# Eight-wide candidate sums for the first expert batch, and a residual row summed inside PSUM

## The diff under test

For head pair 0, `first_route` takes the first eight experts from the 8x8 sums of the eight best keys on each side, before the second eight keys are looked for; the second eight experts come from the 16x16 sums afterwards, with the first eight cut out. `experts` gets a width. At the end, `x2` is put into PSUM bank 4 by two products with the identity ahead of the sum of the `v` rows, so ScalarE and VectorE read the row from PSUM directly, and the vector addition is gone; VectorE's product with the gain now waits for ScalarE's square sum.

```diff
-            act.wait_ge(fin_done, 1)
-            act.activation(g2b[:, 0:BANK], xr[:], ACT.Square, accum_out=ss2[:, 0:1]).then_inc(fss_done, 1)
+            act.wait_ge(peer_done, 1)
+            act.activation(g2b[:, 0:BANK], PS[:, 4, :], ACT.Square, accum_out=ss2[:, 0:1]).then_inc(fss_done, 1)
...
+                for h in range(2):
+                    rows = slice(h * OWN, (h + 1) * OWN)
+                    pe.matmul(PS[rows, 4, :], ident[rows, rows], xr[rows, :], start=True, stop=False)
+
...
-                                   vring[:, s, h * BANK:(h + 1) * BANK], start=(n == 0), stop=last)
+                                   vring[:, s, h * BANK:(h + 1) * BANK], start=False, stop=last)
...
-            def experts(hp, n):
+            def experts(hp, n, width=TOPK):
...
-                eq8 = eq[:, :, part]
-                stage(tt(eq8, pos_f[:, :, part].rearrange("p i (k o) -> p i k o", o=1).broadcast_to([P, 2, 8, TOPK]),
-                         iota16[:].rearrange("p (a b j) -> p a b j", a=1, b=1).broadcast_to([P, 2, 8, TOPK]),
+                eq8 = eq[:, :, part, 0:width]
+                stage(tt(eq8, pos_f[:, :, part].rearrange("p i (k o) -> p i k o", o=1).broadcast_to([P, 2, 8, width]),
+                         iota16[:, 0:width].rearrange("p (a b j) -> p a b j", a=1, b=1).broadcast_to([P, 2, 8, width]),
                          ALU.is_equal))
...
+            def pair_sums(out, width):
+
+                return tt(out.rearrange("p (i j) -> p i j", i=width),
+                          topv[:, 0, 0:width].rearrange("p (i j) -> p i j", j=1).broadcast_to([P, width, width]),
+                          topv[:, 1, 0:width].rearrange("p (i j) -> p i j", i=1).broadcast_to([P, width, width]), ALU.add)
+
+            def first_route():
+
+                dve.wait_ge(s_done, 1)
+                first = slice(0, 8)
+                src = [PS[:, 3, i * P:(i + 1) * P] for i in range(2)]
+                rest = [s_cut[:, i] for i in range(2)]
+                for i in range(2):
+                    ins = dve.max(topv[:, i, first], src[i])
+                stage(ins)
+                for i in range(2):
+                    ins = dve.max_index(topi[:, i, first], topv[:, i, first], src[i])
+                stage(ins)
+                dve.tensor_copy(topf[:, :, first], topi[:, :, first])
+                few = cand[:, 0:64]
+                stage(pair_sums(few, 8))
+                stage(dve.max(selv[:, 0, first], few))
+                stage(dve.max_index(seli[:, first], selv[:, 0, first], few))
+                experts(0, 0, 8)
+
+                ts(gstat[:, 0, 0:1], selv[:, 0, 0:1], -1.0, None, ALU.mult)
+                for i in range(2):
+                    ins = dve.match_replace(rest[i], topv[:, i, first], src[i], NEG)
+                stage(ins)
+                top8(1, [topv[:, i] for i in range(2)], [topi[:, i] for i in range(2)], rest, None)
+                dve.sem_inc(s_used, 1)
+                dve.wait_ge(eid_done, 1)
+                dve.tensor_copy(topf, topi[:])
+                stage(pair_sums(cand, TOPK))
+                stage(dve.match_replace(cand_cut, selv[:, 0, first], cand, NEG))
+                top8(1, [selv[:, 0]], [seli[:]], [cand_cut], None)
+                dve.sem_inc(negmax_done, 1)
+                experts(0, 1)
...
-            route(0)
+            first_route()
...
-            tt(xr[:], PS[:, 4, :], xr[:], ALU.add).then_inc(fin_done, 1)
-            dve.wait_ge(fin_done, 1)
-            tt(junk, xr[:], gfb, ALU.mult).then_inc(fgain_done, 1)
+            dve.wait_ge(fss_done, 1)
+            tt(junk, PS[:, 4, :], gfb, ALU.mult).then_inc(fgain_done, 1)
```

More of the change, by code:

```diff
@@ L275, in build @@
             "q_done q_out qt_done qt_out s_done s_used top_done eid_done negmax_done exp_done")
-        dots_done, gelu_done, lhs_done, v_used, u_used, peer_done, fin_done, fss_done, fstd_done, y_ready = sems(
-            "dots_done gelu_done lhs_done v_used u_used peer_done fin_done fss_done fstd_done y_ready")
+        dots_done, gelu_done, lhs_done, v_used, u_used, peer_done, fss_done, fstd_done, y_ready = sems(
+            "dots_done gelu_done lhs_done v_used u_used peer_done fss_done fstd_done y_ready")
         out_stored = sem("out_stored")
@@ L1104, in top8 @@
                 stage(ins)
-            def experts(hp, n):
+            def experts(hp, n, width=TOPK):
                 part = slice(8 * n, 8 * n + 8)
-                ts(pos_u[:, 0, part], seli[:, part], 4, None, ALU.logical_shift_right)
-                stage(ts(pos_u[:, 1, part], seli[:, part], TOPK - 1, None, ALU.bitwise_and))
+                ts(pos_u[:, 0, part], seli[:, part], width.bit_length() - 1, None, ALU.logical_shift_right)
+                stage(ts(pos_u[:, 1, part], seli[:, part], width - 1, None, ALU.bitwise_and))
                 stage(dve.tensor_copy(pos_f[:, :, part], pos_u[:, :, part]))
-                eq8 = eq[:, :, part]
-                stage(tt(eq8, pos_f[:, :, part].rearrange("p i (k o) -> p i k o", o=1).broadcast_to([P, 2, 8, TOPK]),
-                         iota16[:].rearrange("p (a b j) -> p a b j", a=1, b=1).broadcast_to([P, 2, 8, TOPK]),
+                eq8 = eq[:, :, part, 0:width]
+                stage(tt(eq8, pos_f[:, :, part].rearrange("p i (k o) -> p i k o", o=1).broadcast_to([P, 2, 8, width]),
+                         iota16[:, 0:width].rearrange("p (a b j) -> p a b j", a=1, b=1).broadcast_to([P, 2, 8, width]),
                          ALU.is_equal))
-                stage(tt(eq8, eq8, topf.rearrange("p i (o j) -> p i o j", o=1).broadcast_to([P, 2, 8, TOPK]),
-                         ALU.mult))
+                stage(tt(eq8, eq8, topf[:, :, 0:width].rearrange("p i (o j) -> p i o j", o=1).broadcast_to(
+                    [P, 2, 8, width]), ALU.mult))
                 stage(dve.tensor_reduce(e12[:, :, part], eq8, AX_X, ALU.add))
@@ L1130, in route @@
                 dve.tensor_copy(topf, topi[:])
-                stage(tt(cand.rearrange("p (i j) -> p i j", i=TOPK),
-                         topv[:, 0].rearrange("p (i j) -> p i j", j=1).broadcast_to([P, TOPK, TOPK]),
-                         topv[:, 1].rearrange("p (i j) -> p i j", i=1).broadcast_to([P, TOPK, TOPK]), ALU.add))
+                stage(pair_sums(cand, TOPK))
                 top8(0, [selv[:, hp]], [seli[:]], [cand], [cand_cut])
```

## The program it belongs to

```python
        s1 = jnp.einsum('thk,nk->thn', q[:, :, 0], k1)
        s2 = jnp.einsum('thk,nk->thn', q[:, :, 1], k2)
        v1, i1 = lax.top_k(s1, PEER_TOPK)
        v2, i2 = lax.top_k(s2, PEER_TOPK)
        cand = (v1[..., :, None] + v2[..., None, :]).reshape(PEER_BLOCK, PEER_HEADS, PEER_TOPK * PEER_TOPK)
        sc, ci = lax.top_k(cand, PEER_TOPK)
        e1 = jnp.take_along_axis(i1, ci // PEER_TOPK, axis=-1)
        e2 = jnp.take_along_axis(i2, ci % PEER_TOPK, axis=-1)
        eid = e1 * PEER_KEYS + e2
        gates = jax.nn.softmax(sc, axis=-1)
        u_sel = u_tab[eid]
        act = jax.nn.gelu(jnp.einsum('td,thkd->thk', xb, u_sel).astype(jnp.float32), approximate=False)
        w = (gates * act).astype(xb.dtype)
        return jnp.einsum('thk,thkd->td', w, v_tab[eid])
...
        x = x + peer_ffn(rmsnorm(x, norm2_g[l]), peer_wq[l], peer_k1[l], peer_k2[l], peer_u[l], peer_v[l])
    return rmsnorm(x, final_g)
```

## Where the time went without the edit

| what | before |
|---|---|
| time, median of 3 | 358.88 us |
| time, lowest and highest | 358.36 and 366.13 us |
| time of the profiled execution | 357.28 us |
| span of its slowest core (core 1) | 355.5 us |
| spans of the eight cores | 346.2 to 355.5 us |
| VectorE busy | 194.0 us (55%) |
| GpSimd busy | 152.1 us (43%) |
| rows moved by GpSimd's gathers | 67.12 MB of 93.34 MB |
| one VectorE pass over 256, 128 and 8 elements per partition (TENSOR_TENSOR, FIND_INDEX8, TENSOR_SCALAR) | 0.42, 0.29 and 0.17 us |
| start of the first four gathers | 125.03, 126.43, 127.80 and 129.00 us |
| second batch of eight experts of head pair 0 written | 127.20 us |

### One profiled run, no edit

The page is one execution under the profiler, slowest core; times in us unless marked ns, Lnnn a source line. Parts: engine busy times, 40 slices in busy tenths (PEclk is TensorE's granted clock), DMA queues, the critical chain, the costliest instruction groups (busy, mean ns, idle before and its releaser), DMA issues.

```text
span 355.5 us, 3826 instructions; the slowest of 8 cores (346.2 to 355.5 us)
## 1 busy us (share of the span) xinstructions
PE 233.2 (66%) x1427; PEld 100.6 (28%) x1427; DVE 194.0 (55%) x470; ACT 75.8 (21%) x154; POOL 152.1 (43%) x154
## 2 busy tenths in 40 slices
PE   1999989999977676004644655666464466556493
PEld 0435577699733344002101011011000000100020
DVE  3794728956411773049996526963649544434402
ACT  3844745209451110021200101000101000000101
POOL 7000000004000078613787764888747877854200
PEclk9999999978989968855955555555555555555678
DMA  7999265776096069988899999999999999999931
GB/s 204 248 271 328 113 238 207 258 243 238 2 369 192 0 212 307 302 296 217 233 307 322 323 329 319 336 335 310 324 331 324 333 325 337 333 322 334 325 125 33
DMA packets 23681, 93.34 MB, mean 263 GB/s; under 512 B 2672, under 2 KB 2928, under 8 KB 22384
## 3 DMA queue, kind: packets, MB, share of 16 engines
q0 software_dynamic: 18432, 67.12, 58.4%
q1 hardware_dynamic: 5152, 25.86, 22.4%
q10 hardware_dynamic: 80, 0.13, 0.1%
HBM read 92.84 MB, written 0.26 MB: 262 GB/s over the span
## 4 chain that ended last, share of the span: by engine, by line
PE 32%; DMA 26%; POOL 13%; DVE 9%; another core or an unknown queue 9%; issue 7%; ACT 3%; SPq 0%; POOLq 0%; DVEq 0%; ACTq 0%
DMA reg_c<-v_tab_in,eid 22%; PE PS L603 9%; POOL reg_c L397 7%; POOL reg_c L390 6%; DMA reg_c<-u_tab_in,eid 3%; PE PS L769 3%; PE PS L851 2%; PE PS L707 2%; PE PS L691 2%; PE PS L749 2%; DVE reg_c L1149 2%; PE PS L717 2%; DVE reg_b L1098 2%; DMA reg_a<-winu_in 1%
## 5 line engine op out<-in xcount | busy, mean ns | idle before, releaser
L851 PE MATMUL PS<-reg_c,reg_b 128*64 128x512 f32 x256 | 110.6, 975 | 72.7 <-DMA reg_c<-v_tab_in,eid 51.2
L1149 DVE SCALAR_TENSOR_TENSOR reg_c<-reg_c,xn 128x1024 f32<-128x1024 f32 x64 | 77.2, 1233 | 52.5 <-DMA reg_c<-u_tab_in,eid 42.5
L390 POOL DMA_INDIRECT reg_c<-u_tab_in,eid x64 | 67.5, 1055 | 78.6 <-DVE eid L1119 53.6
L397 POOL DMA_INDIRECT reg_c<-v_tab_in,eid x64 | 74.2, 1159 | 25.8 <-issue 15.9
L851 PEld LDWEIGHTS PS<-reg_c,reg_b 128*64 128x64 f32 x256 | 19.2, 192 | 163.5 <-DMA reg_c<-v_tab_in,eid 86.2
L377 POOL TENSOR_TENSOR reg_a<-hc,vec 128x1984 f32<-128x1984 f32 x1 | 4.1, 4114 | 75.5 <-DVEq L1043 75.5
L603 PE MATMUL PS<-reg_a 128*128 128x512 f32 x64 | 30.9, 632 | 7.1 <-DMA reg_a<-winu_in 7.1
L543 ACT ACTIVATE gact<-dots 128x4 f32<-128x4 f32 x16 | 3.3, 205 | 135.5 <-DVEq L1184 72.4
L603 PEld LDWEIGHTS PS<-reg_a 128*128 128x128 f32 x64 | 12.5, 203 | 21.8 <-issue 14.6
L1164 DVE SCALAR_TENSOR_TENSOR gates<-gates,gstat,gact 128x4 f32<-128x4 f32 x16 | 3.5, 221 | 22.4 <-ACT gact L543 21.0
L820 PE MATMUL PS<-ident,q_sb 128*128 128x128 f32 x8 | 2.2, 374 | 18.2 <-ACT q_sb L527 15.6
(11 more groups left out here) (253 smaller groups left out, 298.5 us busy)
## 6 DMA issues: line engine op xcount, KB each, us to landing
reg_a<-wq_in SPq DMA_DIRECT2D x3, 2048.0 KB, 9.7
reg_a<-winc_in SPq DMA_DIRECT2D x2, 2048.0 KB, 13.1
reg_b<-wout_in SPq DMA_DIRECT2D x2, 2048.0 KB, 9.9
reg_a<-xw_in SPq DMA_DIRECT2D x8, 256.0 KB, 5.7
reg_a<-winu_in SPq DMA_DIRECT2D x8, 256.0 KB, 8.3
reg_c<-wq_in SPq DMA_DIRECT2D x2, 1024.0 KB, 6.8
reg_a<-wdiag_in SPq DMA_DIRECT2D x1, 1984.0 KB, 9.3
reg_c<-u_tab_in,eid POOLq DMA_INDIRECT x64
```

The source lines that it names most:

```text
L390: pool.indirect_dma_start(uring[:, s, :], None, u_tab, bass.IndirectOffsetOnAxis(ap=eid[:, hp, k:k + 1], axis=0)).then_inc(u_full[s], 16)
L397: pool.indirect_dma_start(vring[:, s, :], None, v_tab, bass.IndirectOffsetOnAxis(ap=eid[:, hp, k:k + 1], axis=0)).then_inc(v_full[s], 16)
L851: mm = pe.matmul(PS[h * OWN:(h + 1) * OWN, 4, :], v_lhs[:, b % LHS_SLOTS, n % BATCH, :], vring[:, s, h * BANK:(h + 1) * BANK], start=(n == ...
L1149: ins = stt(uring[:, s, :], uring[:, s, :], 1.0, xn[:], ALU.mult, ALU.mult, accum_out=dots[:, hp, k:k + 1])
```

## Measured

Slower: a run takes 0.66% more time than it did.

| | before | after |
|---|---|---|
| median of 20 runs each | 358.77 us | 360.04 us |
| ratio to before, 95% interval | | 1.0066, 1.0034 to 1.0098 |
| execution whose rows are shown | 357.28 us | 363.78 us |
| span of its slowest core | 355.5 us (core 1) | 362.0 us (core 5) |

The account below looks back on a forecast made before the run. The prediction took the gathers (DMA) to bound the kernel from first gather to last `v` row. Savings of 3.3 + 0.7 - 0.1 = 3.9 us, less 0.5 us for ScalarE's stand, gave 355.5 us, range 353.2 to 358.4 us.

Parts of the forecast that it names:

- The DMA bounds the gather phase, so an earlier first gather brings the end forward by as much.: First gather to last `v` row: DMA 1.00 busy at 325 GB/s mid-phase; the head start carries through unless later starved.
- The choice of the first experts gets shorter by 3.3 us of 7.0.: Routing before first gather: second top-eight pass out (1.3 us), three cuts out (0.9 us), six passes narrowed (1.1 us).
- The end gets shorter by 0.6 us.: Kernel end: addition and hand-over leave the path, 0.7 us; VectorE's gain product costs back 0.1 us or less.
- I take off 0.5 us for ScalarE's stand; the slowest core may be another one.: Gather phase: 0.5 us off the gain, as gathers drain during ScalarE's stand and a head start only lengthens the gap.
- the stand of 16.4 us ahead of a query copy: Slowest core before: ScalarE stood 16.4 us, held up by something outside the engines, while the gathers drained.
- the 3.9 us that I had added up for the rest: Whole kernel: 3.3 us from routing plus 0.7 us at the end less 0.1 us for the gain product.
- The strongest way to a slower kernel: Query-copy stall is a load behind gathers, lengthened about 1.5 us; head start lost, about 360 us; no chance of its own.

## Review

### Why the prediction was wrong

**The main cause of the measured outcome.** The change starts the gathers 3.2 us earlier, but on a few cores, and the metric is the slowest of them, the ring of ten `u` buffers then stood full for longer, because ScalarE's program has its first gelu behind all four query copies and one of these copies was released late. On core 5 of the changed kernel the query products of head pair 2 were recorded as ended at 135.44 us and were released to ScalarE at 152.65 us. VectorE stood behind the gelu, and GpSimd stood for 16.8 us with a full `u` ring; between 160 and 170 us the DMA share was 0.19, against 0.99 on core 2. Core 5 ended at 362.0 us and core 2 at 343.5 us. Before, GpSimd's stand on the slowest core was 9.1 us and the DMA share there 0.82. What shows it: when only ScalarE's order was changed, so that gelus didn't stand behind the copies, the ratio to before fell from 1.0066 to 0.9851 (0.9788 to 0.9913), although one core still had a report that was 24.3 us late. When only the first gather was held back, past the second eight experts, and all else of the change kept, it was 0.9992 (0.9949 to 1.0035). With the new routing alone and the old end the kernel took 1.0046 of before (0.9994 to 1.0097), with two cores whose GpSimd stood for 17.3 and 18.6 us, so the identity products aren't needed for it.

**"The DMA bounds the gather phase, so an earlier first gather brings the end forward by as much."** Right in the main, not in its size. From the first top-eight pass to the end of the span, cores 4 to 7 took 229.4 to 232.6 us before. With the gathers held until all query products were done, 14 us later than before, the eight cores took 241.5 to 247.8 us, 14 us more. For a gain the rows are less clear: on the cores without a late report it took 223.7 to 226.7 us with the whole change (cores 2, 3 and 6), on average 5.5 us less than before where I had 3.9 us, and 228.5 to 231.5 us with the new routing alone (cores 0 to 3), on average 0.8 us less where I had 3.3 us. These are single executions.

**"The choice of the first experts gets shorter by 3.3 us of 7.0."** Right: 7.9 us from the first top-eight pass to the first gather before, 4.7 us after. The second eight experts came 10.1 us after the first top-eight pass, as before, and GpSimd didn't wait for them.

**"The end gets shorter by 0.6 us."** Right: from TensorE's release to the store 2.93 us before and 2.17 us after, 0.76 us. With the end changed alone the kernel ran at 1.0007 of before, 0.9963 to 1.0052, which is too wide to show it in the time.

**"I take off 0.5 us for ScalarE's stand; the slowest core may be another one."** This is the step that failed. I had the stand of 16.4 us ahead of a query copy on the slowest core before, saw that a head start only makes the gap after it longer, and still put it at 0.5 us, with no row for that figure, as the loss of a core that the others would escape. But the metric picks the core on which it is worst. I didn't follow where the stand goes: through ScalarE's program order into the ring. Counted from the first top-eight pass, GpSimd ran into the full ring at 28.8 us instead of 32.2 us, so the head start was spent waiting, and it got on again at 45.6 us instead of 41.3 us. Its stand grew from 9.1 to 16.8 us, by 7.7 us, where I had 0.5 us for all of it. That outweighs the 3.9 us that I had added up for the rest.

**"The strongest way to a slower kernel: a load queued behind gathers lengthens the stand by 1.5 us, about 360 us."** The time came out there, at 360.04 us, but that agreement is luck. ScalarE's longest stand grew from 16.4 to 23.3 us and GpSimd's by 7.7 us, not 1.5 us, and the head start was lost on a few cores only. The load queued behind the gathers isn't shown either. On core 5, which stood until 152.65 us, the last packets of the two instruction queues before that time came between 128 and 136 us, and all 1531 packets between 136 and 153 us were the gathers' own. So no load came in at the end of the stand. The Trainium skill, "Runtime: NRT & Kernel Launch", section "Instruction fetch mechanics", says that an engine's sequencer fetches its next instructions in blocks of 16 KiB over its own DMA queue while it executes the current ones; the trace agrees with the size, 11 packets of 0.18 MB in all on one of these queues.

**What stays open** is why TensorE's report is late. On core 5 there are 17.2 us between the recorded end of the last product and ScalarE's start, and no run tells whether the product itself or only its report was held. The Trainium skill, "Perfetto Trace Analysis", section "Summary: the profiler window per engine type", says that TensorE's window ends at an estimated end and leaves out the propagation of the semaphore; the trace agrees that the two can lie apart, by these 17.2 us. Nor is it shown that an earlier start of the gathers makes the report later: it was late by 10 us on core 1 before and by 17 us on core 5 after, the held start gave 10 us, but the kernel before with ScalarE's order alone changed gave 20 us, one execution each. And a part of the recording can't be excluded, as the last section shows.

### What to carry to other kernels

Read a stand on the slowest core as a part of the metric, not as noise to be discounted: follow it through the program order of the engine that stands, to the buffer that it keeps from coming free. Where one engine both evicts work for a later stage and feeds the stage that turns a transfer ring, put the ring's work first: here that order alone was worth 0.7 per cent, and 1.5 per cent together with the head start and the shorter end (the intervals of the two overlap slightly). A head start on a DMA-bound phase pays only if nothing empties the queue later, and on several cores only if that holds on each of them.

### What the runs showed of the hardware

- With gathers in flight, the release of TensorE's product to ScalarE came up to 24.3 us after the matmul's recorded end. It came at the last product of head pair 2 or 3. With the gathers held until these products were done, it came on none of the eight cores, in one execution.
- It came on cores of one die at a time. In the profiled executions of the changed kernel, of the routing alone, of the end alone, of the held start and of the new order on top of the change it was cores of 4 to 7; in those of the kernel before and of the kernel before with the new order it was cores of 0 to 3.
- The same four cores are those whose trace lacks part of the semaphore records: after the change 2305 to 3103 of about 3525 are there on cores 4 to 7, and core 5, with the fewest, had the latest report; cores 0 to 3 have all. Gathers in flight were not enough for a late report: on no core with all its records did a query copy that ScalarE stood waiting for start more than 0.06 us after the recorded end of its product. Missing records were not enough either: with the gathers held until the products were done, cores 0 to 3 had 2398 to 3068 of them and no late report. Whether the recording has a part in the delay is open.
- MAX8 over 64 elements per partition took 0.23 us and over 256 took 0.43 us; FIND_INDEX8 took 0.22 and 0.42 us.
- ScalarE's square over 512 elements took 0.60 us from PSUM and 0.63 us from SBUF.
